# A linear recurrence's gate products: from fp32 operands to three products of fp32r halves

## The chip, the cores and the metric

The kernel runs on one core of a Trainium2 chip. The metric is the device time of one launch in microseconds (us). TensorE (PE) multiplies and also turns tiles round, VectorE (DVE) and ScalarE (ACT) do elementwise work, GpSimd (POOL) does elementwise work more slowly, and SyncE (SP) issues DMAs. Each engine takes its instructions in order and waits on semaphores for the others.

## The reference, cut to what matters

Two blocks follow one another, on 1024 positions of width 1024, all in fp32. The first has two layers. Layer 0 mixes by windowed attention, layer 1 by a gated linear recurrence run in both directions; both add an attention over a memory of 256 rows, and an MLP of width 4096 follows each. The change touches layer 1's recurrence:

```python
def rg_lru(x, wa, ba, wx, bx, lam, reverse):
    r = jax.nn.sigmoid(block_diag_linear(x, wa, ba))
    i = jax.nn.sigmoid(block_diag_linear(x, wx, bx))
    log_a = -LRU_C * r * jax.nn.softplus(-lam)
    a = jnp.exp(log_a)
    u = jnp.sqrt(-jnp.expm1(2.0 * log_a)) * (i * x)
    _, h = lax.associative_scan(_linear_combine, (a, u), axis=1, reverse=reverse)
    return h

p = h @ w_in                                   # xb, gate, memory queries
xc = centred_depthwise_conv(xb, conv_w, conv_b)
y = (rg_lru(xc, wa[0], ba[0], wx[0], bx[0], lam[0], False)
     + rg_lru(xc, wa[1], ba[1], wx[1], bx[1], lam[1], True)) * jax.nn.gelu(gate)
mo = memory_attention(mq, mk, mv)
```

`block_diag_linear` has 8 blocks of 128 x 128. So each of 8 blocks of 128 channels has four small products (r and i, forward and backward) of a 128 x 128 weight with the convolution's output `xc` of 128 x 1024.

## The kernel before

Nearly all of the work is "jobs": a job makes 128 rows of a product over a depth of 1024. Its weights come as one 512 KB tile `wraw` from `wjobs` (SP's queue). They are split into `whi`, their fp32r rounding, and `wlo`, the rest; the activations lie split as `Hhi` and `Hlo`. `job_part` (L536) issues three fp32r matmuls of 128x512, hi by hi, hi by lo and lo by hi, so a job is 48 matmuls into one half of the PSUM tensor `G`. Most jobs' weights are split by POOL (L424, L426).

The recurrence, `lru` on each engine, goes over j = 0 to 7, two jobs for each j: the convolution's input into `G[:, 0]` and the gelu gate's input into `G[:, 1]`. The order is written out by hand.

- PE (L887 on): the job of gate j, then a wait for `xc` (l_xc), for the gate weights `lw` and for ACT's emptying of the PSUM tensor `AUX`; `gates(par, 0)`, the forward pair of products; the job of input j+1; `gates(par, 1)`, the backward pair. A call of `gates` (L879) is four matmuls of 128x512 whose operands `lw` and `xc` are plain fp32.
- DVE (L2084 on): `convolve(j)` (xb at L2085, then L2088 and three of L2090), `low_of` (L2099, a `wlo`), then `behind(j-1)`: i times xc (L2106, two), the expm1 factor (L2109, two), and between them and the rest `gate_of(j)` (L2129) and another `low_of`; then product and scan for each direction (L2115, L2117, L2115, L2119), the sum (L2121) and the product with the gelu gate (L2125).
- ACT (L1467 on): the sigmoids of the backward pair of j-1, six activations of `decays(j-1)` (L1478 to L1480), `gelu(j)` (L1489), a `whi` cast (L1459), two square roots (L1485), the sigmoids of the forward pair of j, the DMA of the next `lw`, another `whi` cast. In this stretch ACT and DVE split the weights, and POOL has no work.

After j = 7 comes the memory attention of layer 1. PE waits there for keys and values `MK` and `MV` (kv_in), which ACT loads from `kv_tiles` (L1171, L1172) while the norm ahead of the recurrence is worked out, and for queries that DVE writes inside `behind(7)` (L1768).

Of the kernel before, what the change touches and what calls it, by code (L numbers as in the profile page):

```python
# [16 lines left out]
F32R = mybir.dt.float32r  # L17
# [5 lines left out]
P = 128  # L23
# [102 lines left out]
def build(nc, xT, memT, pos, wjobs, lru_w, alpha_w, alpha_up, pool_w, vec, const, masks, pair_masks, inv_count,  # L126
          ln_rows, scratch, gate_tiles, kv_tiles, out):
    with ExitStack() as ctx:
# [70 lines left out]
        xb = sb("xb", [P, S + 8], F32, U_AT + 4 * KB)  # L199
        xc = [sb("xc0", [P, S], F32, U_AT + 9 * KB), sb("xc1", [P, S], F32, U_AT + 13 * KB)]  # L200
        decay_c = sb("decay_c", [P, 80], F32, U_AT + 56 * KB)
        decay_k = sb("decay_k", [P, 32], F32, R_AT + 17 * KB - 128)
# [91 lines left out]
        def attn_sems(name):  # L294
# [4 lines left out]
        q_half, q_raw, mq_half, mq_raw = sem("q_half"), sem("q_raw"), sem("mq_half"), sem("mq_raw")  # L299
        trig, swapped, rot_ok, zeroed = sem("trig"), sem("swapped"), sem("rot_ok"), sem("zeroed")  # L300
        k_hi, k_lo, vt, vcopied = sem("k_hi"), sem("k_lo"), sem("vt"), sem("vcopied")
# [6 lines left out]
            sem("l_" + k) for k in ("dec", "xc", "mm", "sig", "exp", "a2", "e", "sq", "ix", "h", "sum", "y"))  # L308
        l_dx, l_de = sem("l_dx"), sem("l_de")
        g_in, g_low, g_lowc, g_z, g_abs, g_min, g_zero = (sem("g_" + k) for k in ("in", "low", "lowc", "z", "abs", "min", "zero"))  # L310
# [51 lines left out]
        def _(sp):  # L362
# [31 lines left out]
            loads(MEM_JOBS // 2 + 1, START["q"] // 2, w_split)  # L394
            sp.wait_ge(zeroed, 2)
            sp.wait_ge(evac["act"], 3 + BASE["k"]["act"])
# [21 lines left out]
        def _(pool):  # L418
# [42 lines left out]
            pool.memset(xb[:, S + 1:S + 3], 0.0).then_inc(pads, 1)  # L461
            split(START["lru"] + 2, START["lru"] // 2 + 1, 0, True)

            pool.wait_ge(w_hi, START["mq1"])
# [51 lines left out]
        def _(pe):  # L516
# [353 lines left out]
            def lru():  # L870


                shift = 1 + BASE["lru"]["dve"] - START["lru"]

                def gates(par, dr):

                    for g in range(2):
                        for c in range(2):
                            mm = pe.matmul(AUX[:, 2 * g + c, :], lw[:, par, 2 * dr + g, :], xc[par][:, c * 512:(c + 1) * 512],  # L879
                                           start=True, stop=True)  # L880
                    mm.then_inc(l_mm, 1)

                def block_of(j, i, par, ahead=True):

                    for q in range(16):
                        next_part(q, j * 2 + (START["lru"] + 1), 1, shift, eng="dve")
                    pe.wait_ge(l_xc, j + 1)  # L887
                    pe.wait_ge(lw_in[par], i * 16 + 16)
                    pe.wait_ge(l_sig, j * 4 + 4)
                    gates(par, 0)  # L890
                    if ahead:
                        for q in range(16):
                            next_part(q, j * 2 + (START["lru"] + 2), 0, shift, eng="dve")
                    else:
                        psum_waits("mq1", 0, 0)
                        job(START["mq1"], 0, Hhi, Hlo, None)
                    pe.wait_ge(l_sig, j * 4 + 6)
                    gates(par, 1)

                psum_waits("lru", 0, 0)  # L900
                job(START["lru"], 0, Hhi, Hlo, (norm_s["lo"], tiles_before("nmix1")))
                sum_squares("nmix1", S)
                with pe.Fori(0, 3) as i:
                    for par in range(2):
                        block_of(i * 2 + par, i, par)
                block_of(6, 3, 0)
                block_of(7, 3, 1, ahead=False)

# [225 lines left out]
        def _(act):  # L1134
# [25 lines left out]
            def norm_mix1():  # L1160

                r = NORMS.index("nmix1")
                for k in range(KT):
                    act.wait_ge(evac["dve"], 3 + BASE["down03"]["dve"] + k)
                    act.activation(Hhi[:, k, :], X[:, k, :], ACT.Copy, scale=vcol("mix_norm", 8 + k)).then_inc(norm_s["hi"], 1)
                    if k >= 2:
                        act.wait_ge(norm_s["acc"], KT * r + k - 1)
                    act.activation(squares_1[:, k % 2, :], X[:, k, :], ACT.Square).then_inc(norm_s["sq"], 1)
                act.dma_start(scratch[0], X[:]).then_inc(x_saved, 16)
                act.wait_ge(norm_s["acc"], KT * r + KT)  # L1170
                act.dma_start(MK[:].rearrange("p a n -> p (a n)"), kv_tiles[0]).then_inc(kv_in, 16)  # L1171
                act.dma_start(MV[:].rearrange("p t a n -> p (t a n)"), kv_tiles[1]).then_inc(kv_in, 16)  # L1172
                act.wait_ge(norm_s["ssq"], r + 1)
                act.activation(rstd_1[:], sums(S), ACT.Sqrt, bias=eps_col, scale=1.0 / D).then_inc(norm_s["r"], 1)
# [270 lines left out]
            def lru():  # L1445
# [45 lines left out]
                def block_of(j, par, jm1, j1, j2):  # L1491

                    if jm1 is not None:
                        sigmoids(jm1, 1 - par, 1)
                        decays(jm1, 1 - par)
                    gelu(j)
                    if j1 is not None:
                        high_of(j * 2 + (L0 + 3), j + (L0 // 2 + 1), 1)
                    if jm1 is not None:
                        roots(jm1)  # L1500
                    sigmoids(j, par, 0)
                    if j1 is not None:
                        input_of(j1, 1 - par)
                    if j2:
                        high_of(j * 2 + (L0 + 4), j + (L0 // 2 + 2), 0)
# [8 lines left out]
                block_of(7, 1, 6, None, False)  # L1514
                sigmoids(7, 1, 1)
                decays(7, 1)
                roots(7)
# [183 lines left out]
        def _(dve):  # L1701
# [105 lines left out]
            def angles():  # L1807
# [11 lines left out]
                for n, (t, quarter) in enumerate(((mixed[:, 3, :], 0.0), (mixed[:, 4, :], 0.25))):  # L1819
# [9 lines left out]
                    dve.wait_ge(trig, n + 1)  # L1829
                dve.memset(partners_k[:], 0.0).then_inc(zeroed, 1)  # L1830
                dve.memset(partners[:], 0.0).then_inc(zeroed, 1)

# [219 lines left out]
            def decay_factors():  # L2052
# [4 lines left out]
                c = decay_k[:, 0:16]  # L2057
                dve.tensor_scalar(s, lam, -1.0, None, ALU.mult).then_inc(l_dx, 1)
                dve.wait_ge(l_dx, 1)
                dve.tensor_tensor(decay_c[:, 0:16], lam, s, ALU.max).then_inc(l_dec, 1)  # L2060
# [14 lines left out]
            def lru():  # L2075
# [4 lines left out]
                dve.nop().then_inc(l_y, 2)  # L2080
                dve.wait_ge(pads, 1)

                def convolve(j, par):
# [5 lines left out]
                    for tap in range(1, 4):  # L2089
                        ins = dve.scalar_tensor_tensor(x, xb[:, tap:tap + S], dcol("conv_w", j + 8 * tap), x, ALU.mult, ALU.add)  # L2090
                        if tap < 3:
                            chain.link(ins)
                        else:
                            ins.then_inc(l_xc, 1)

                def low_of(n, par):
# [34 lines left out]
                def block_of(j, par, jm1, x_ahead=True, g_ahead=True):  # L2131
# [3 lines left out]

                    def between():
                        gate_of(j)
                        if g_ahead:
# [3 lines left out]

                L0 = START["lru"]
                convolve(0, 0)
                gate_of(0)
                low_of(L0 + 3, 1)
# [360 lines left out]
```

## Time and profile before

| what | value |
|---|---|
| median of three runs | 3652.66 us (3648.69 to 3657.25) |
| the profiled execution | 3656.96 us |
| its span, first to last instruction | 3655.2 us |
| PE busy | 3515.4 us, 96% of the span |
| DVE, ACT, POOL busy | 1723.2, 984.6, 1060.7 us |
| the recurrence's eight rounds | about 1380 to 1633 us of the span |

A busy PE is not PE at its peak: a matmul's row gives its own duration, while back to back they overlap, so what a matmul costs is the distance between the starts of two rows. A row with "x8" has several instructions in a run, with the time from the first start to the last end. An fp32 matmul appears as two instructions. PEclk is the granted clock of TensorE, 1.00 for 2.4 GHz and 0.50 for 1.2 GHz.

### The profile page before, as it was taken

How to read it: one execution, taken by the hardware profiler on the slowest of the kernel's cores; microseconds unless marked ns; L12 is line 12 of the kernel's file. 1: busy time of each engine (PE TensorE's matmuls, PEld its weight loads, DVE VectorE, ACT ScalarE, POOL GpSimd, SP SyncE). 2: the span in 40 equal slices, each digit the busy share in tenths (PEclk: the TensorE clock that was granted, in tenths of full speed). 3: DMA queues.
4: the chain of work that ended last, by engine and by line, in shares of the span. 5: the costliest groups of instructions: out<-in, count | busy, mean ns of one | idle time of the engine just before them, and what ended most of it. 6: DMA issues, size and time to landing. Idle time of an engine off the chain costs nothing. (4 is left out here: it accounts for less than half of the span.)

```text
span 3655.2 us, 44517 instructions
## 1 busy us (share of the span) xinstructions
PE 3515.4 (96%) x16494; PEld 2883.7 (79%) x16494; DVE 1723.2 (47%) x1938; ACT 984.6 (27%) x1592; POOL 1060.7 (29%) x588
## 2 busy tenths in 40 slices
PE   7989989999999999979999999999999999999999
PEld 6878878888888886757888888888688888767877
DVE  6346662533434356874254343436535434443444
ACT  3346750201010115753020101012433233202011
POOL 0111033333333330013333333333245354322350
PEclk9999999999999999989999999999999999999999
DMA  5110012111111121110211111111211111111241
GB/s 181 37 34 19 20 38 86 58 52 46 52 46 46 52 80 70 43 55 18 86 58 51 47 46 52 46 50 51 79 58 51 46 61 43 55 43 52 92 133 75
DMA packets 58439, 210.87 MB, mean 58 GB/s; under 512 B 6672, under 2 KB 11280, under 8 KB 56672
## 3 DMA queue, kind: packets, MB, share of 16 engines
q1 hardware_dynamic: 47504, 159.67, 13.4%
q10 hardware_dynamic: 10832, 49.84, 3.7%
q8 instruction: 63, 1.03, 0.1%
q14 instruction: 40, 0.33, 0.0%
HBM read 186.15 MB, written 22.02 MB: 57 GB/s over the span
## 5 line engine op out<-in xcount | busy, mean ns | idle before, releaser
L536 PE MATMUL G<-Hhi,whi 128*128 128x512 f32 x2528 | 1010.5, 400 | 17.0 <-issue 5.1
L536 PE MATMUL G<-Hhi,wlo 128*128 128x512 f32 x2528 | 987.3, 391 | 0.0
L536 PE MATMUL G<-Hlo,whi 128*128 128x512 f32 x2528 | 987.2, 391 | 0.0
L424 POOL CAST whi<-wraw 128x1024 fp32r<-128x1024 f32 (+1 forms) x255 | 266.2, 1044 | 2311.6 <-PE G L536 1096.7
L426 POOL TENSOR_TENSOR wlo<-wraw,whi 128x1024 fp32r<-128x1024 f32 (+1 forms) x255 | 625.3, 2452 | 20.4
L536 PEld LDWEIGHTS G<-Hhi,whi 128*128 128x128 f32 x2528 | 476.6, 189 | 127.4 <-issue 20.2
L536 PEld LDWEIGHTS G<-Hlo,whi 128*128 128x128 f32 x2528 | 476.7, 189 | 101.2 <-issue 5.7
L536 PEld LDWEIGHTS G<-Hhi,wlo 128*128 128x128 f32 x2528 | 476.1, 188 | 100.4
L536 PE MATMUL G<-Uhi,whi 128*128 128x512 f32 x1024 | 398.5, 389 | 0.0
L536 PE MATMUL G<-Uhi,wlo 128*128 128x512 f32 x1024 | 398.5, 389 | 0.0
L536 PE MATMUL G<-Ulo,whi 128*128 128x512 f32 x1024 | 398.5, 389 | 0.0
L2017 DVE TENSOR_TENSOR T<-T 128x1024 f32<-128x1024 f32 x64 | 154.8, 2419 | 442.5 <-ACT Uhi L1431 442.5
L1429 ACT ACTIVATE T<-G 128x1024 f32<-128x1024 f32 x64 | 65.8, 1029 | 1062.1 <-PE G L536 1062.1
L536 PEld LDWEIGHTS G<-Ulo,whi 128*128 128x128 f32 x1024 | 192.2, 188 | 39.9
L536 PEld LDWEIGHTS G<-Uhi,whi 128*128 128x128 f32 x1024 | 192.3, 188 | 39.9
L536 PEld LDWEIGHTS G<-Uhi,wlo 128*128 128x128 f32 x1024 | 192.2, 188 | 39.8
L2031 DVE TENSOR_TENSOR T<-G,r 128x1024 f32<-128x1024 f32 x48 | 58.8, 1224 | 287.1 <-PE G L536 287.1
L2034 DVE TENSOR_TENSOR X<-T,X 128x1024 f32 x48 | 160.5, 3343 | 7.4 <-DVE T L2031 5.7
L480 POOL TENSOR_TENSOR dq<-gq,dec 128x1024 f32<-128x1024 f32 x32 | 94.9, 2967 | 111.8 <-ACT dec L1539 68.1
L777 PE MATMUL AUX<-vals,probsT 128*128 128x64 f32 x704 | 95.4, 271 | 0.0
L777 PEld LDWEIGHTS AUX<-vals,probsT 128*128 128x128 f32 x704 | 91.4, 197 | 0.1
L2020 DVE TENSOR_TENSOR Ulo<-T,Uhi 128x1024 f32 (+1 forms) x64 | 78.4, 1225 | 9.9 <-DVE T L2017 9.8
(341 smaller groups left out, 4759.5 us busy)
## 6 DMA issues: line engine op xcount, KB each, us to landing
wraw<-wjobs SPq DMA_DIRECT2D x292, 512.0 KB, 3.3
scratch<-X ACTq DMA_DIRECT2D x2, 4096.0 KB, 14.0
gate_tiles<-gate_st ACTq DMA_DIRECT2D x16, 512.0 KB, 2.9
T<-gate_tiles ACTq DMA_DIRECT2D x16, 512.0 KB, 3.6
X<-xT ACTq DMA_DIRECT2D x1, 4096.0 KB, 16.4
X<-xT ACTq DMA_DIRECT2D x4, 1024.0 KB, 4.9
X<-scratch ACTq DMA_DIRECT2D x4, 1024.0 KB, 4.9
X<-scratch SPq DMA_DIRECT2D x4, 1024.0 KB, 11.5
```

The source lines that it names most:

```text
L424: pool.tensor_copy(whi[:, par, 0:kt], wraw[:, par, 0:kt]).then_inc(w_hi, 1)
L426: pool.tensor_tensor(wlo[:, par, 0:kt], wraw[:, par, 0:kt], whi[:, par, 0:kt], ALU.subtract)\
L480: pool.tensor_tensor(dq[:], gq[:], dec[:], ALU.mult).then_inc(g_dq, 1)
L536: mm = pe.matmul(G[:, par, cols], w[:, par, k, :], x[:, k, cols], start=(k == 0 and j == 0), stop=(k == kt - 1 and j == 2))
L777: mm = pe.matmul(AUX[:, 3, h * HD:(h + 1) * HD], probsT[:, v % 2, t * P:(t + 1) * P], vals[:, k0 + t, p // 2 * HD:(p // 2 + 1) * HD], star ...
L1429: act.activation(T[:, par, :], G[:, par, :], ACT.Relu).then_inc(evac["act"], 1)
L2017: dve.tensor_tensor(T[:, par, :], T[:, par, :], T[:, par, :], ALU.mult).then_inc(up_sq, 1)
L2020: dve.tensor_tensor(Ulo[:, m, :].rearrange("p a n -> p (a n)"), T[:, par, :], Uhi[:, m, :].rearrange("p a n -> p (a n)"), ALU.subtract).th ...
L2031: dve.tensor_tensor(T[:, par, :], G[:, par, :], r2[:], ALU.mult).then_inc(late_x, 1)
L2034: dve.tensor_tensor(xm, T[:, par, :], xm, ALU.add).then_inc(evac["dve"], 1)
```

## The change

Each of the gates' operands gets two halves. `xc_hi` is the fp32r rounding of `xc`, cast by ACT behind `decays(j-1)` and ahead of `gelu(j)`. `xc_lo` is the rest, subtracted by DVE in `input_low`, as the first thing in `between`, ahead of `gate_of(j)`. `lw_hi` and `lw_lo` are made by POOL for all four gate weights of a block (128x512), for j = 0 once `xc` is there, later once the backward pair of the block before is done. `gates` issues hi by hi, lo by hi and hi by lo for each of its four tiles: 12 fp32r matmuls for 4 fp32 ones. PE waits for both halves ahead of the forward pair.

`xc_hi` and `xc_lo` lie at the address of `MK` and `MV`, so the two loads from `kv_tiles` move from ahead of the recurrence to behind the last sigmoids. The semaphores `zeroed` and `l_dx` are dropped for `pads` and the chain's, with the same order of work.

```diff
@@ gpsimd @@
             split(START["lru"] + 2, START["lru"] // 2 + 1, 0, True)
+            for j in range(8):
+                pool.wait_ge(lw_in[j % 2], j // 2 * 16 + 16)
+                if j:
+                    pool.wait_ge(l_mm, 2 * j)
+                else:
+                    pool.wait_ge(l_xc, 1)
+                pool.tensor_copy(lw_hi[:], lw[:, j % 2]).then_inc(l_ws, 1)
+                pool.wait_ge(l_ws, 2 * j + 1)
+                pool.tensor_tensor(lw_lo[:], lw[:, j % 2], lw_hi[:], ALU.subtract).then_inc(l_ws, 1)
@@ tensor @@
-                def gates(par, dr):
+                def gates(dr):
...
-                            mm = pe.matmul(AUX[:, 2 * g + c, :], lw[:, par, 2 * dr + g, :], xc[par][:, c * 512:(c + 1) * 512],
-                                           start=True, stop=True)
+                            for n, (w, x) in enumerate(((lw_hi, xc_hi), (lw_lo, xc_hi), (lw_hi, xc_lo))):
+                                mm = pe.matmul(AUX[:, 2 * g + c, :], w[:, 2 * dr + g, :], x[:, c * 512:(c + 1) * 512],
+                                               start=(n == 0), stop=(n == 2))
...
-                    pe.wait_ge(l_xc, j + 1)
-                    pe.wait_ge(lw_in[par], i * 16 + 16)
+                    pe.wait_ge(l_ws, j * 2 + 2)
+                    pe.wait_ge(l_xs, j * 2 + 2)
@@ scalar @@
-                act.dma_start(MK[:].rearrange("p a n -> p (a n)"), kv_tiles[0]).then_inc(kv_in, 16)
-                act.dma_start(MV[:].rearrange("p t a n -> p (t a n)"), kv_tiles[1]).then_inc(kv_in, 16)
...
                         decays(jm1, 1 - par)
+                    wait_apart(act, l_xc, j + 1)
+                    act.copy(xc_hi[:], xc[par][:]).then_inc(l_xs, 1)
                     gelu(j)
...
                 sigmoids(7, 1, 1)
+
+                act.dma_start(MK[:].rearrange("p a n -> p (a n)"), kv_tiles[0]).then_inc(kv_in, 16)
+                act.dma_start(MV[:].rearrange("p t a n -> p (t a n)"), kv_tiles[1]).then_inc(kv_in, 16)
                 decays(7, 1)
@@ vector @@
+                def input_low(j, par):
+                    dve.wait_ge(l_xs, j * 2 + 1)
+                    dve.tensor_tensor(xc_lo[:], xc[par][:], xc_hi[:], ALU.subtract).then_inc(l_xs, 1)
...
                     def between():
+                        input_low(j, par)
                         gate_of(j)
```

On DVE, in the loop's body (j odd), ahead of the gelu gate's evacuation; before:

```order
L2108 ISA
L2109 SCALAR_TENSOR_TENSOR lt_103<-lt_103,rg_104 128x1024 [waits l_exp]
L2108 REGISTER_ALU
L2109 SCALAR_TENSOR_TENSOR T<-T,rg_104 128x1024 [waits l_exp]
L2129 ISA [waits job_done]
L2129 TENSOR_TENSOR mixed<-G,rstd_71 128x1024
L2098 REGISTER_ALU [waits w_split]
L2099 TENSOR_TENSOR wlo<-wraw,whi 128x1024 [waits w_hi]
```

and after:

```order
L2132 ISA
L2133 SCALAR_TENSOR_TENSOR lt_107<-lt_107,rg_108 128x1024 [waits l_exp]
L2132 REGISTER_ALU
L2133 SCALAR_TENSOR_TENSOR T<-T,rg_108 128x1024 [waits l_exp]
L2117 REGISTER_ALU
L2118 TENSOR_TENSOR xc_lo<-xc_99,xc_hi 128x1024 [waits l_xs]
L2153 ISA [waits job_done]
L2153 TENSOR_TENSOR mixed<-G,rstd_71 128x1024
L2122 REGISTER_ALU [waits w_split]
L2123 TENSOR_TENSOR wlo<-wraw,whi 128x1024 [waits w_hi]
```

The subtraction that makes xc_lo, with a wait for ACT's cast, now stands between the expm1 factors and the evacuation of the gate's job.

On PE, at the forward pair of j = 5; before:

```order
L536 MATMUL G<-Hhi,wlo 128x512
L887 REGISTER_ALU
L889 ISA [waits lw_in1,l_xc]
L879 MATMUL AUX<-xc_99,lw 128x512 [waits l_sig]
L879 MATMUL AUX<-xc_99,lw 128x512 x3
L551 REGISTER_ALU
L531 REGISTER_ALU [waits evac_dve]
L536 MATMUL G<-Hhi,whi 128x512 [waits w_split]
```

and after:

```order
L553 MATMUL G<-Hhi,wlo 128x512
L905 REGISTER_ALU
L907 ISA [waits l_xs,l_ws]
L897 MATMUL AUX<-xc_hi,lw_hi 128x512 [waits l_sig]
L897 MATMUL AUX<-xc_hi,lw_lo 128x512
L897 MATMUL AUX<-xc_lo,lw_hi 128x512
L897 MATMUL AUX<-xc_hi,lw_hi 128x512
L897 MATMUL AUX<-xc_hi,lw_lo 128x512
```

Four matmuls that waited for xc and lw are now twelve (five of them shown) that wait for the halves.

## Rows read from the trace of the kernel before

**Rows 1.** The page: busy us, share of the span, instructions of each engine.
```profile
PE 3515.4 (96%) x16494; PEld 2883.7 (79%) x16494; DVE 1723.2 (47%) x1938; ACT 984.6 (27%) x1592; POOL 1060.7 (29%) x588
```

**Rows 2.** Windows: us, busy of PE, PEld, DVE, ACT, POOL, granted clock, DMA, GB/s.
```profile
1417.00:1563.00 146.00, 146.00 (x569) 106.61 (x567) 117.55 (x92) 103.94 (x95) 0.00 (x0) 1.00 0.13 45
```

**Rows 3.** Timeline of PE in rounds 0 to 6: start, us, engine, line, what, count.
```profile
1391.57 0.39 PE L536 MATMUL G<-Hlo,whi 128*128 128x512 f32 x1
...
1402.02 0.39 PE L536 MATMUL G<-Hhi,wlo 128*128 128x512 f32 x1
1402.24 3.59 PE L879 MATMUL AUX<-xc,lw 128*128 128x512 f32 x8
...
1405.91 0.40 PE L536 MATMUL G<-Hlo,whi 128*128 128x512 f32 x1
...
1574.16 3.59 PE L879 MATMUL AUX<-xc,lw 128*128 128x512 f32 x8
```

**Rows 4.** Timeline of DVE over one round; in brackets its idle time before.
```profile
1475.31 1.22 DVE L2129 TENSOR_TENSOR mixed<-G,rstd 128x1024 f32 x1
1480.04 1.23 DVE L2099 TENSOR_TENSOR wlo<-wraw,whi 128x1024 fp32r<-128x1024 f32 x1 [3.51 <-ACT whi L1459]
1482.41 1.23 DVE L2115 TENSOR_TENSOR ig<-ig,lt 128x1024 f32<-128x1024 f32 x1 [1.15 <-ACT lt L1485]
...
1492.26 1.22 DVE L2085 TENSOR_TENSOR xb<-G,rstd 128x1024 f32<-128x1024 f32 x1
```

**Rows 5.** Timeline of ACT over the same round.
```profile
1459.83 1.04 ACT L1459 CAST whi<-wraw 128x1024 fp32r<-128x1024 f32 x1 [2.02 <-issue]
1463.36 1.12 ACT L1467 ACTIVATE rg<-AUX,vecs 128x1024 f32<-128x1024 f32 x1 [2.49 <-PE AUX L879]
...
1472.25 1.14 ACT L1480 ACTIVATE rg<-rg,decay_k 128x1024 f32<-128x1024 f32 x1
...
1485.65 1.11 ACT L1467 ACTIVATE ig<-AUX,vecs 128x1024 f32<-128x1024 f32 x1
```

**Rows 6.** Timeline of DVE: the gate's evacuation in rounds 1, 6 and 7.
```profile
1417.26 1.22 DVE L2129 TENSOR_TENSOR mixed<-G,rstd 128x1024 f32 x1
...
1562.33 1.22 DVE L2129 TENSOR_TENSOR mixed<-G,rstd 128x1024 f32 x1
...
1595.32 1.21 DVE L2129 TENSOR_TENSOR mixed<-G,rstd 128x1024 f32<-128x1024 f32 x1
```

**Rows 7.** Timeline of POOL, alone and beside DVE, then DVE's row at that time.
```profile
1347.96 2.40 POOL L426 TENSOR_TENSOR wlo<-wraw,whi 128x1024 fp32r<-128x1024 f32 x1
...
1589.96 3.22 POOL L426 TENSOR_TENSOR wlo<-wraw,whi 128x1024 fp32r<-128x1024 f32 x1
...
1590.88 3.38 DVE L2109 SCALAR_TENSOR_TENSOR lt<-lt,rg 128x1024 f32<-128x1024 f32 x1
```

**Rows 8.** Groups by shape, POOL at half a tile: busy us, mean ns, idle before.
```profile
L426 POOL TENSOR_TENSOR wlo<-wraw,whi 128x512 fp32r<-128x512 f32 x16 | 20.6, 1289 | 1.3
L424 POOL CAST whi<-wraw 128x512 fp32r<-128x512 f32 x16 | 9.8, 611 | 74.1 <-issue 38.5 <-PE G L536 35.6
```

**Rows 9.** Timeline of PE and ACT at the first and last round's waits.
```profile
1384.85 6.65 PE L879 MATMUL AUX<-xc,lw 128*128 128x512 f32 x8 [3.77 <-DVE xc L2090]
...
1605.80 5.40 PE L879 MATMUL AUX<-xc,lw 128*128 128x512 f32 x8 [2.82 <-ACT ig L1467]
...
1611.33 1.11 ACT L1467 ACTIVATE rg<-AUX,vecs 128x1024 f32<-128x1024 f32 x1 [5.58 <-PE AUX L879]
...
1623.20 2.05 PE L631 MATMUL AUX<-MK,T 128*128 128x256 f32 x4 [12.00 <-DVE T L1768]
```

**Rows 10.** Windows, columns as in group 2, at those waits.
```profile
1385.00:1391.00 6.00, 6.00 (x9) 2.46 (x9) 1.97 (x2) 3.27 (x3) 0.00 (x0) 0.51 0.00 0
...
1606.00:1611.00 5.00, 5.00 (x8) 1.84 (x8) 4.97 (x2) 0.00 (x0) 3.07 (x1) 0.67 0.11 38
```

**Rows 11.** The page's DMA issues: KB each, us from issue to landing.
```profile
wraw<-wjobs SPq DMA_DIRECT2D x292, 512.0 KB, 3.3
```

More of the change, by code:

```diff
@@ L200, in build @@
         xc = [sb("xc0", [P, S], F32, U_AT + 9 * KB), sb("xc1", [P, S], F32, U_AT + 13 * KB)]
+        xc_hi = sb("xc_hi", [P, S], F32R, R_AT + 8 * KB)
+        xc_lo = sb("xc_lo", [P, S], F32R, R_AT + 12 * KB)
+        lw_hi = sb("lw_hi", [P, 4, P], F32R, R_AT)
+        lw_lo = sb("lw_lo", [P, 4, P], F32R, R_AT + 2 * KB)
         decay_c = sb("decay_c", [P, 80], F32, U_AT + 56 * KB)
@@ L299, in build @@
         q_half, q_raw, mq_half, mq_raw = sem("q_half"), sem("q_raw"), sem("mq_half"), sem("mq_raw")
-        trig, swapped, rot_ok, zeroed = sem("trig"), sem("swapped"), sem("rot_ok"), sem("zeroed")
+        trig, swapped, rot_ok = sem("trig"), sem("swapped"), sem("rot_ok")
         k_hi, k_lo, vt, vcopied = sem("k_hi"), sem("k_lo"), sem("vt"), sem("vcopied")
@@ L308, in build @@
             sem("l_" + k) for k in ("dec", "xc", "mm", "sig", "exp", "a2", "e", "sq", "ix", "h", "sum", "y"))
-        l_dx, l_de = sem("l_dx"), sem("l_de")
+        l_de = sem("l_de")
+        l_xs, l_ws = sem("l_xs"), sem("l_ws")
         g_in, g_low, g_lowc, g_z, g_abs, g_min, g_zero = (sem("g_" + k) for k in ("in", "low", "lowc", "z", "abs", "min", "zero"))
@@ L394, in _ @@
             loads(MEM_JOBS // 2 + 1, START["q"] // 2, w_split)
-            sp.wait_ge(zeroed, 2)
+            sp.wait_ge(pads, 2)
             sp.wait_ge(evac["act"], 3 + BASE["k"]["act"])
@@ L886, in block_of @@
                         next_part(q, j * 2 + (START["lru"] + 1), 1, shift, eng="dve")
-                    pe.wait_ge(l_xc, j + 1)
-                    pe.wait_ge(lw_in[par], i * 16 + 16)
+                    pe.wait_ge(l_ws, j * 2 + 2)
+                    pe.wait_ge(l_xs, j * 2 + 2)
                     pe.wait_ge(l_sig, j * 4 + 4)
-                    gates(par, 0)
+                    gates(0)
                     if ahead:
@@ L897, in block_of @@
                     pe.wait_ge(l_sig, j * 4 + 6)
-                    gates(par, 1)
+                    gates(1)
                 psum_waits("lru", 0, 0)
@@ L1829, in angles @@
                     dve.wait_ge(trig, n + 1)
-                dve.memset(partners_k[:], 0.0).then_inc(zeroed, 1)
-                dve.memset(partners[:], 0.0).then_inc(zeroed, 1)
+                dve.memset(partners_k[:], 0.0).then_inc(pads, 1)
+                dve.memset(partners[:], 0.0).then_inc(pads, 1)
             def rotate_keys(n, buf):
@@ L2057, in decay_factors @@
                 c = decay_k[:, 0:16]
-                dve.tensor_scalar(s, lam, -1.0, None, ALU.mult).then_inc(l_dx, 1)
-                dve.wait_ge(l_dx, 1)
+                chain.link(dve.tensor_scalar(s, lam, -1.0, None, ALU.mult))
                 dve.tensor_tensor(decay_c[:, 0:16], lam, s, ALU.max).then_inc(l_dec, 1)
@@ L2080, in lru @@
                 dve.nop().then_inc(l_y, 2)
-                dve.wait_ge(pads, 1)
+                dve.wait_ge(pads, 3)
                 def convolve(j, par):
@@ L2144, in lru @@
                 convolve(0, 0)
+                input_low(0, 0)
                 gate_of(0)
```

## The prediction, made before the changed kernel ran

> **What bounds the kernel now.** The page comes first: PE is busy for 96% of the span [rows 1], so time is bought on PE or lost by making it wait. Second, the windows over rounds 1 to 6 of the recurrence: PE is busy for all of the 146 us, at a granted clock of 1.00, DVE for 117.55, ACT for 103.94 and POOL for nothing [rows 2]. Third, the waits within the rounds: PE waits only at the first forward pair (3.77 us, for DVE's xc) and at the last backward pair (2.82 us, for ACT's sigmoid); then 12.00 us to the memory attention [rows 9].
>
> So PE sets the pace, but by how much? PE's round is (1574.16 - 1402.24) / 6 = 28.65 us [rows 3]. DVE's is (1562.33 - 1417.26) / 5 = 29.01 us, from the evacuation of one gate (call its start F) to that of the next [rows 6]. DVE is thus already the slower ring, by 0.36 us a round, and eats up a lead that it had at the start; at the last round PE waits. DVE's 29.01 us hold two waits for ACT, 3.51 and 1.15 us [rows 4], but both come behind F and because of it: ACT's gelu needs F, its cast of whi stands behind the gelu, the square roots behind that. DVE's ring is therefore closed. Work put on it ahead of F isn't absorbed in its idle time, it makes the round longer.
>
> **The products.** Back to back, the fp32r matmuls of a job start (1402.02 - 1391.57) / 46 = 0.227 us apart. A call of gates takes from 1402.24 to the job's second matmul at 1405.91, less one such step: 3.44 us [rows 3]. The twelve new ones have a job's shapes and change weights at each matmul, as a job does: 12 x 0.227 = 2.72 us. That is 0.72 us less per call, 16 x 0.72 = 11.5 us less on PE in all, if PE is what sets the pace.
>
> **The cast on ACT.** xc_hi costs 1.04 us, as the whi cast of the same size [rows 5]. Its place matters more. Count from T0, the start of the backward pair of j-1. The results are there 2.72 us later plus 0.17 for the last one's end and 0.2 for the semaphore (before: 1459.55 to 1463.36, 3.81 for a row of 3.59): the sigmoids start at T0 + 3.1. From the first sigmoid to the end of the last of six decays ACT needs 1472.25 + 1.14 - 1463.36 = 10.0 us [rows 5]. Then the cast, 1.0, and DVE's subtraction, 1.2 (as L2099's 1.23 [rows 4]): xc_lo is ready at T0 + 15.3 at the earliest. PE wants it at T0 + 2.72 + 48 x 0.227 = T0 + 13.6. So even with a DVE that is always free, PE waits for 1.7 us in every round. The changed PE ring is at least 15.3 + 2.72 + 10.9 = 28.9 us, no shorter than before: the products' gain is gone before DVE is looked at.
>
> **The subtraction on DVE.** It stands ahead of F: +1.22 us per round on the ring that is already the longest.
>
> **POOL's halves of lw.** Half tiles take 0.61 us for a cast and 1.29 us for a subtraction [rows 8], 1.9 us per round, on an engine that had nothing to do here. They start when the backward pair is done, and DVE is then in convolve, at the start of its busiest stretch. What is POOL's work worth to DVE? L426 alone takes 2.40 us; beside DVE it takes 3.22, and DVE's L2109 beside it 3.38 where it takes 1.22 otherwise [rows 7]. DVE lost 2.16 us to 2.40 us of POOL's work, a ratio of 0.9: 1.9 x 0.9 = 1.7 us per round. The bounds are 0 (DVE happens to be idle, or reading one operand from PSUM) and (2.16 + 0.82) / 2.40 x 1.9 = 2.4. I take 1.7, as the measured pair has the same operations. The Trainium skill (SBUF — State Buffer, Who interferes with whom) says that DVE with two SBUF inputs and GpSimd share a port as an exclusive lock, so the later one stands still until the first is done. By that rule the price is the full 1.9 us per round and the sum below 1.3 us larger; the rows, where both got longer, lie close to it.
>
> **Round.** DVE ring: 29.01 + 1.22 + 1.7 = 31.9 us, +2.9. The other ring, through PE and ACT, is 28.9 plus what the clock costs. PE will idle for 31.9 - 27.2 = up to 4.7 us ahead of each forward pair. Such waits are followed by the lower clock: after 3.77 us PE was granted 0.51, and a call took 6.65 us for 3.59; after 2.82 us 0.67, and 5.40 [rows 9, 10]. So 1.8 to 3.1 us per round: the second ring is 30.7 to 32.0, about level with DVE's. DVE's 31.9 stands.
>
> **Start.** Round 0: the first forward pair waits for the cast and the subtraction behind the convolution, 1.04 + 1.22 + 0.2 = 2.5 us later than 1384.85; at the lower clock its 12 matmuls take 12 x 0.454 = 5.4 us where the fp32 ones took 6.4. In round 1, ACT's chain from the first backward pair carries the cast and the subtraction into F. F of round 1 comes at 1419.3 instead of 1417.26: +2.0.
>
> **Middle.** Six rounds from F(1) to F(7), +2.9 each: 17.4. POOL's splits for the memory queries, which already stretch the last of them (33.0 us instead of 29.0 [rows 6]), stay as they are.
>
> **End.** Before, the last sigmoids start at 1611.33, 16.0 us after F(7), with a wait of PE and a lowered clock inside [rows 6, 9]. After, PE starts the last forward pair at F(7) and needs 2.72 + 10.9 for the pair and the job, 1.8 for the clock, then 3.1 to the sigmoids: 18.5. +2.5. From there to the first scores it is 11.9 us as before. MK and MV are loaded in this time: a 512 KB load lands in 3.3 us [rows 11], two one after the other in 6.6, under a cover of 11.9. Their move costs nothing; without the cover it would be up to 6.6 us. In front of the recurrence they gave up nothing that PE waited for.
>
> **Sum.** 2.0 + 17.4 + 2.5 = 21.9 us slower. From the profiled execution, 3656.96, that is 3678.9; it ran 4.3 us above the median of the three runs, so against the median, 3652.66, 3674.5. I forecast 3674.
>
> **Rivals.**
> - PE keeps the pace, faster by 11.5 us: 3641. For it: PE is busy all the time in rows 2, and DVE idles for 4.7 us a round. Against it: xc_lo would have to be there 13.6 us after T0, and ACT's chain alone takes 15.3. It decides for this rival if the cast and subtraction pass ahead of part of the decays; nothing in the order does that. Chance 0.06.
> - POOL and the clock cost nothing: the round grows by 1.22, and 2.0 + 7.3 + 0.8 = 10.1: 3663. For it: DVE's first instruction of convolve reads PSUM, and there are short gaps in its chain. Against it: rows 7. Chance 0.18.
> - Both cost their upper bounds: DVE +1.22 + 2.4 = 3.6 a round, end +3.9: 2.0 + 21.7 + 3.9 = 27.6: 3680; more if the low clock lasts past the pair. Chance 0.15.
> - Part of it is absorbed and the result is within 0.2%, some 7.3 us and about what can be told from no change here. It would need DVE's waits for ACT to shrink by 2 us a round, and they come from a chain that the change leaves alone. Chance 0.07.
> - The change does not do what it says, that is, the twelve matmuls take an fp32 pass's 0.43 us each: 5.2 us per call. PE's ring then is 31.4, still below DVE's 31.9, and only the end grows, by 2.4: 3677. It lies in the forecast's own range.
>
> **Numbers.** Forecast as worked out, 0.54; the rest as above. The range from 3660 to 3683 takes in the case without POOL and clock and nearly all of the upper bounds. Slower by over 0.2%: 0.87; within: 0.07; faster: 0.06.
>
> **What would show it.** PE's waits in the rounds, nil before, are for DVE's xc_lo, once per round ahead of the forward pair, 2 to 4 us each, with a granted clock below 1.00 over rounds 1 to 6. A call of gates at the full clock is 2.7 us. F to F is 31 to 33 us. Some convolution or L2125 rows on DVE are longer than before beside POOL's two new rows. MK and MV land before the first scores. It is wrong if xc_lo is ready before the job of gate j ends, if PE waits for POOL's l_ws, or if DVE's round stays at 29 to 30 us.

## The result, and the profile after

| | before | changed |
|---|---|---|
| median, first comparison (four runs each) | 3654.10 us | 3676.98 us |
| ratio, 95% interval | | 1.0061, 1.0049 to 1.0073 |
| median, second comparison (19 and 5 runs) | 3656.49 us | 3672.69 us |
| ratio, 95% interval | | 1.0041, 1.0028 to 1.0054 |
| span of the profiled execution | 3655.2 us | 3676.2 us |

The changed kernel is slower, by 22.9 us in the first comparison and 16.2 us in the second, some 0.4 to 0.6%.

The page of the changed kernel, engines' busy time, which answers to [rows 1]:

```profile
PE 3516.9 (96%) x16558; PEld 2905.0 (79%) x16558; DVE 1735.2 (47%) x1946; ACT 992.7 (27%) x1600; POOL 1077.1 (29%) x604
```

PE's share of the whole span looks the same, and tells nothing of this stretch. The windows over the same 146 us as in [rows 2] do (busy of PE, PEld, DVE, ACT, POOL, granted clock, DMA, GB/s):

```profile
1417.00:1563.00 146.00, 133.74 (x560) 108.59 (x559) 116.88 (x88) 99.48 (x93) 11.00 (x9) 0.95 0.12 41
```

PE was busy for all 146 us; now it is idle for 12.3 of them and its mean clock is 0.95. The waits of PE from 1360 to 1665 us say for what (us in total, times, longest):

```profile
PE AUX L897 <- DVE xc_lo L2118: 19.3, 6, 7.0
PE AUX L648 <- DVE T L1789: 12.0, 1, 12.0
PE AUX L656 <- ACT probs L1281: 10.0, 1, 10.0
PE AUX L897 <- issue: 9.0, 2, 7.2
```

The first row is the new wait, for the low half of xc, with 7.0 us in round 0 and 1.8 to 3.2 us in rounds 1 to 5. The second and third belong to the memory attention and stood there before. The two without a releaser (1.8 and 7.2 us) stand at the same place as the first, the forward pairs of rounds 6 and 7: DVE's subtraction at 1608.37 ends just before the pair starts at 1609.68. Before, the rounds held two waits, 3.77 and 2.82 us [rows 9].

The backward call in round 2, on PE's timeline (it answers to [rows 3]):

```profile
1465.47 0.39 PE L897 MATMUL AUX<-xc_hi,lw_hi 128*128 128x512 f32 x1
1465.70 0.39 PE L897 MATMUL AUX<-xc_hi,lw_lo 128*128 128x512 f32 x1
...
1467.96 0.39 PE L897 MATMUL AUX<-xc_lo,lw_hi 128*128 128x512 f32 x1
1468.19 0.39 PE L553 MATMUL G<-Hhi,whi 128*128 128x512 f32 x1
```

Twelve matmuls take 1468.19 - 1465.47 = 2.72 us, where four fp32 ones took 3.44. So the products are cheaper, as worked out. What the halves cost is on DVE; here is one round (it answers to [rows 4]; in brackets the idle time before):

```profile
1466.89 1.22 DVE L2105 TENSOR_TENSOR xb<-G,rstd 128x1024 f32<-128x1024 f32 x1
1468.31 0.82 DVE L2108 TENSOR_SCALAR xc<-xb,vecs 128x1024 f32<-128x1024 f32 x1 [0.20 <-DVE xb L2105]
1469.27 1.40 DVE L2110 SCALAR_TENSOR_TENSOR xc<-xb,vecs,xc 128x1024 f32<-128x1024 f32 x1 [0.15 <-DVE xc L2108]
1470.82 3.51 DVE L2110 SCALAR_TENSOR_TENSOR xc<-xb,vecs,xc 128x1024 f32<-128x1024 f32 x2 [0.15 <-DVE xc L2110]
...
1479.93 1.22 DVE L2118 TENSOR_TENSOR xc_lo<-xc,xc_hi 128x1024 fp32r<-128x1024 f32 x1
1481.06 1.22 DVE L2153 TENSOR_TENSOR mixed<-G,rstd 128x1024 f32 x1
1485.79 1.23 DVE L2123 TENSOR_TENSOR wlo<-wraw,whi 128x1024 fp32r<-128x1024 f32 x1 [3.51 <-ACT whi L1475]
```

The subtraction takes 1.14 us from start to start. DVE's wait of 3.51 us behind the gate's evacuation F is there unchanged: it swallowed nothing. And here is POOL at that time, and one round later, where the third row is DVE's:

```profile
1468.49 1.10 POOL L477 CAST lw_hi<-lw 128x512 fp32r<-128x512 f32 x1 [30.02 <-PE AUX L897]
1469.67 2.15 POOL L479 TENSOR_TENSOR lw_lo<-lw,lw_hi 128x512 fp32r<-128x512 f32 x1
...
1498.85 1.29 POOL L479 TENSOR_TENSOR lw_lo<-lw,lw_hi 128x512 fp32r<-128x512 f32 x1
1499.42 1.28 DVE L2108 TENSOR_SCALAR xc<-xb,vecs 128x1024 f32<-128x1024 f32 x1 [0.19 <-DVE xb L2105]
```

In the first of the two rounds DVE's convolution is 0.12 + 0.80 = 0.92 us longer than it is alone (1.28 and 2.71), and POOL's subtraction takes 2.15 for 1.29. In the second DVE loses 0.47 us (L2108 takes 1.28 for 0.81), POOL nothing.

F in rounds 1 and 7 (it answers to [rows 6]):

```profile
1419.42 1.22 DVE L2153 TENSOR_TENSOR mixed<-G,rstd 128x1024 f32 x1
...
1609.51 1.21 DVE L2153 TENSOR_TENSOR mixed<-G,rstd 128x1024 f32<-128x1024 f32 x1
```

With the sum of squares ahead of round 0 (its first PE row at 1368.27 before, at 1369.06 now) and the first scores (1623.20 and 1640.16) this cuts the stretch in three:

| part | before | changed | difference | forecast |
|---|---|---|---|---|
| sum of squares to F of round 1 | 48.99 | 50.36 | +1.4 | +2.0 |
| F of round 1 to F of round 7 | 178.06 | 190.09 | +12.0 | +17.4 |
| F of round 7 to the first scores | 27.88 | 30.65 | +2.8 | +2.5 |
| the stretch | 254.93 | 271.10 | +16.2 | +21.9 |

The span grew by 21.0 us: 0.8 lie ahead of the stretch, 16.2 in it, and 4.0 from the first scores to the end, 2036.0 against 2032.0 us. Of the middle part's 12.0 us the first five rounds have 2.1 us each, and the last, from F of round 6 to F of round 7, has 1.7 (34.65 for 32.99).

### The profile page after: what moved, and what is told of

Read it like the earlier page. It is cut to its first block and busy times, and to the rows that moved or that the text cites. A ratio compares the mean times of both kernels' runs of the same rounds, so it can differ in the third digit from the quotient of the medians.

```text
span 3676.2 us, 44697 instructions
## 1 busy us (share of the span) xinstructions
PE 3516.9 (96%) x16558; PEld 2905.0 (79%) x16558; DVE 1735.2 (47%) x1946; ACT 992.7 (27%) x1600; POOL 1077.1 (29%) x604
## 5 line engine op out<-in xcount | busy, mean ns | idle before, releaser
L553 PE MATMUL G<-Hhi,whi 128*128 128x512 f32 x2528 | 1006.3, 398 | 17.4 <-issue 4.8
L431 POOL CAST whi<-wraw 128x1024 fp32r<-128x1024 f32 (+1 forms) x255 | 264.1, 1036 | 2117.3 <-issue 977.4
```

The source lines that it names most:

```text
L431: pool.tensor_copy(whi[:, par, 0:kt], wraw[:, par, 0:kt]).then_inc(w_hi, 1)
L553: mm = pe.matmul(G[:, par, cols], w[:, par, k, :], x[:, k, cols], start=(k == 0 and j == 0), stop=(k == kt - 1 and j == 2))
```

## The experiments

Theory: two closed rings set the round. One is DVE's: the convolution of j up to F, then ACT's gelu, the whi cast, the roots, and back to DVE's products and scans. The other goes through PE: the backward pair, ACT's sigmoids and decays, the cast, the subtraction, the forward pair, a job. The change lengthens both by work on them. A ring is closed when each of its waits is for something that the ring itself set off; a run opens it by moving work off that chain. Rival one: PE sets the pace and what counts is what it multiplies. Rival two: only the wait for xc_lo counts. Rival three: the sum of DVE's work counts, wherever it stands.

In every run the mean round is taken from F of round 1 to F of round 6, and the stretch as above:

| run | round | stretch | median | ratio to before, 95% |
|---|---|---|---|---|
| before | 29.01 | 254.9 | | |
| changed | 31.09 | 271.1 | 3676.98 | 1.0061, 1.0049 to 1.0073 |
| changed_again | 31.10 | 271.6 | 3672.69 | 1.0041, 1.0028 to 1.0054 |
| e3_products_only | 29.02 | 253.3 | 3654.58 | 0.9999, 0.9989 to 1.0008 |
| e1_pool_once | 30.49 | 264.8 | 3669.48 | 1.0043, 1.0027 to 1.0060 |
| e2_sub_once | 29.25 | 255.7 | 3656.72 | 1.0009, 1.0000 to 1.0019 |
| e4_kv_late | 29.02 | 255.2 | 3653.89 | 0.9996, 0.9986 to 1.0006 |
| e5_gate_first | 30.86 | 273.4 | 3677.93 | 1.0074, 1.0058 to 1.0091 |
| e8_early_halves | 30.51 | 264.1 | 3664.95 | 1.0031, 1.0021 to 1.0042 |
| e9_roots_first | 30.35 | 261.7 | 3662.63 | 1.0023, 1.0012 to 1.0034 |
| e7_order_fp32 | 28.61 | 248.7 | 3650.86 | 0.9996, 0.9987 to 1.0006 |
| order_fp32_again | 28.61 | 248.9 | 3653.61 | 0.9996, 0.9988 to 1.0005 |
| e6_order_halves | 27.15 | 241.2 | 3643.05 | 0.9975, 0.9966 to 0.9985 |
| order_halves_again | 27.15 | 240.7 | 3644.98 | 0.9968, 0.9956 to 0.9979 |

### The products alone

```diff
                 pool.wait_ge(l_mm, 2 * j)
...
+                if j:
+                    pool.nop().then_inc(l_ws, 2)
+                    continue
                 pool.tensor_copy(lw_hi[:], lw[:, j % 2]).then_inc(l_ws, 1)
...
-                    pe.wait_ge(l_xs, j * 2 + 2)
+                    pe.wait_ge(l_xs, 2)
+                    pe.wait_ge(l_xc, j + 1)
...
-                    wait_apart(act, l_xc, j + 1)
-                    act.copy(xc_hi[:], xc[par][:]).then_inc(l_xs, 1)
+                    if jm1 is None:
+                        wait_apart(act, l_xc, j + 1)
+                        act.copy(xc_hi[:], xc[par][:]).then_inc(l_xs, 1)
...
-                        input_low(j, par)
                         gate_of(j)
```

> The changed kernel with its twelve fp32r products per call, but the halves of xc and of the gate weights are made once, for block 0, and never again (that work of ACT, DVE and POOL is left out for blocks 1 to 7, so the recurrence's values are not the reference's). PE waits for the convolution as in the kernel before. Theory (DVE's ring sets the round): the distance from one evacuation of the gate to the next stays at 29.0 us, PE gets idle time of 1 to 2 us per round in the place of its saving, and the total is within 3 us of the kernel before, 3651 to 3655. Rival (PE sets the round, the products' 0.72 us per call come through): round 27.2 to 27.5 us, total 3642.

The round is 29.02 us, before's to a hundredth, and the total is before's (0.9999). The saving on PE is there as waiting. PE's waits from 1360 to 1665 us:

```profile
PE AUX L900 <- ACT ig L1487: 9.7, 6, 3.4
PE AUX L900 <- DVE xc_lo L2123: 7.1, 1, 7.1
```

The six waits for ACT's sigmoid, 9.7 us, stand where before had one of 2.8. Sixteen calls at 0.72 us less are 11.5 us on PE; the stretch is 1.6 us shorter than before's, nothing of it shows in the mean round or in the median, and rival one falls. Even with the halves for nothing the change would have gained nothing in this order.

### POOL's share

Only the edit to POOL's loop from the experiment above.

> The changed kernel, but POOL makes the gate weights' halves only for block 0; for the others it only signals (left out: those halves, so the values are not the reference's). It prices POOL's work beside DVE. By the forecast's 1.7 us per round, seven rounds give 12 us: 3665. By the profile of the changed kernel, where the round is 31.06 us against 29.01 + 1.14 for the subtraction, POOL costs 0.9 us per round: 6 us, 3671, and the round is 30.15 us. If POOL costs nothing the time stays at 3677.

3669.5, and the stretch is 6.3 us shorter than the changed kernel's, as the changed kernel's profile had it and half of what I had forecast. That price rests on one profile of each kernel: the medians are of different comparisons, 14.7 us above before here and 22.9 and 16.2 us above it for the changed kernel, so they don't settle it. Nor is it the same in all rounds. The five rounds up to F of round 6 give 3.0 of the 6.3 us, 0.6 a round, and the last round alone 2.7 (31.92 for 34.65), where POOL's splits for the memory queries now meet other rows of DVE. The round is 30.49, 0.3 above what was expected. It alternates between 30.2 and 31.0, and DVE's timeline shows why:

```profile
1476.51 1.23 DVE L2136 SCALAR_TENSOR_TENSOR T<-T,rg 128x1024 f32<-128x1024 f32 x1 [0.80 <-ACT rg L1499]
1477.65 1.22 DVE L2121 TENSOR_TENSOR xc_lo<-xc,xc_hi 128x1024 fp32r<-128x1024 f32 x1
```

In the longer rounds DVE waits for the last of ACT's decays: there the ring through PE is the later one. PE's waits before the two forward pairs were:

```profile
1448.11 0.79 PE L900 MATMUL AUX<-xc_hi,lw_hi 128*128 128x512 f32 x1 [2.72 <-DVE xc_lo L2121]
...
1479.14 0.49 PE L900 MATMUL AUX<-xc_hi,lw_hi 128*128 128x512 f32 x1 [2.02 <-DVE xc_lo L2121]
```

The pair behind the wait of 2.72 us ran slowly (its first row takes 0.79 us, with a granted clock of 0.66 from 1448 to 1453 us, against 0.49 at 1.00 from 1479 to 1484). PE was then late, the sigmoids were late, and DVE waited. The next wait, of 2.02 us, came without that loss. That the wait brought the lower clock is read from the order of the rows; no run shows it by itself.

### DVE's subtraction

```diff
-                        input_low(j, par)
                         gate_of(j)
...
-                    pe.wait_ge(l_xs, j * 2 + 2)
+                    pe.wait_ge(l_xs, j + 2)
```

> The changed kernel, but DVE makes xc_lo only for block 0; PE then waits for ACT's cast alone (left out: the other subtractions, so the values are not the reference's). Theory (DVE's ring with the subtraction ahead of the gate's evacuation): the round loses 1.14 us, from 31.06 to 29.9, 8 us in all: 3669. Rival (the ring through PE, ACT's decays and the cast is what binds): PE's wait ends with the cast instead, the round is 28.9 us plus the lowered clock's 0 to 2 and the total between 3665 and 3677.

More than either expected: 3656.7, the round 29.25. Take the round apart: 31.09 - 1.14 = 29.95 was my expectation. The other 0.7 is POOL and the lower clock: PE's longest wait over rounds 1 to 6 is now 1.21 us, and its matmuls behind the waits take 0.50 us at most. With PE ahead of DVE again, the backward pair ends earlier against DVE's round, and POOL's two instructions meet other work:

```profile
1460.92 1.51 DVE L2149 TENSOR_TENSOR mixed<-rg,mixed 128x1024 f32 x1
1462.36 1.21 DVE L2105 TENSOR_TENSOR xb<-G,rstd 128x1024 f32<-128x1024 f32 x1
1463.77 0.81 DVE L2108 TENSOR_SCALAR xc<-xb,vecs 128x1024 f32<-128x1024 f32 x1 [0.20 <-DVE xb L2105]
1464.74 1.28 DVE L2110 SCALAR_TENSOR_TENSOR xc<-xb,vecs,xc 128x1024 f32<-128x1024 f32 x1 [0.15 <-DVE xc L2108]
```

beside POOL's

```profile
1460.48 0.88 POOL L477 CAST lw_hi<-lw 128x512 fp32r<-128x512 f32 x1 [25.69 <-PE AUX L897]
1461.44 2.15 POOL L479 TENSOR_TENSOR lw_lo<-lw,lw_hi 128x512 fp32r<-128x512 f32 x1
```

Only L2149 is longer, by 0.29 us (1.23 alone), and POOL bears the rest, 2.15 for 1.29. 29.01 + 0.29 = 29.3 is the round measured. At the end F to the first scores is 26.84 us, 3.8 less than in the changed kernel, since the last forward pair doesn't wait any more for the subtraction. So the parts aren't a sum: the subtraction by itself is 1.14 us a round, and with PE made to wait for it POOL's work falls onto the convolution and the lower clock appears. What I named "the subtraction" in the expectation was the first of three effects.

### The loads of keys and values alone

In the kernel before:

```diff
-                act.dma_start(MK[:].rearrange("p a n -> p (a n)"), kv_tiles[0]).then_inc(kv_in, 16)
-                act.dma_start(MV[:].rearrange("p t a n -> p (t a n)"), kv_tiles[1]).then_inc(kv_in, 16)
                 act.wait_ge(norm_s["ssq"], r + 1)
...
                 sigmoids(7, 1, 1)
+                act.dma_start(MK[:].rearrange("p a n -> p (a n)"), kv_tiles[0]).then_inc(kv_in, 16)
+                act.dma_start(MV[:].rearrange("p t a n -> p (t a n)"), kv_tiles[1]).then_inc(kv_in, 16)
                 decays(7, 1)
```

> The kernel before with one edit: keys and values for the memory attention are loaded behind the last sigmoids, as in the changed kernel. Forecast: 0 us (3654), both land before the first scores, 12 us after those sigmoids. Rival: they land late, or the two issues hold up ACT's decays: up to 6.6 us, 3661.

0.9996, and the stretch is 255.2 for 254.9. ACT issues both while its first sigmoid runs, and the first scores still wait for DVE's queries, not for the load:

```profile
1611.88 1.11 ACT L1465 ACTIVATE rg<-AUX,vecs 128x1024 f32<-128x1024 f32 x1 [5.58 <-PE AUX L879]
1611.92 0.33 ACTq L1514 DMA_DIRECT2D MK<-kv_tiles  x1
1612.29 0.46 ACTq L1515 DMA_DIRECT2D MV<-kv_tiles  x1
```

The move costs nothing.

### The gate's evacuation first

```diff
-                        input_low(j, par)
                         gate_of(j)
+                        input_low(j, par)
```

> The changed kernel with two calls exchanged on DVE: the gate's evacuation (and what ACT does on it) goes ahead of the subtraction that makes xc_lo. Same work. Theory (work ahead of the evacuation lengthens DVE's ring, work behind it falls into DVE's wait of 3.5 us for ACT's cast of whi): DVE's ring is 29.0 + 0.9 for POOL = 29.9 us. But xc_lo comes 1.1 us later, so the ring through PE is 30.1 us plus the lowered clock, and that one binds: round 30.2 to 31, total 3671 to 3677. Rival (DVE's total work counts, not its place): round 31.06 us, 3677.

3677.9, round 30.86: inside the theory's span, and too near to the rival's 31.06 and 3677 to decide between them. It gains 3.4 us from F of round 1 to F of round 7 and loses 5.3 behind it, where xc_lo is late: the last forward pair starts 4.6 us after F, for 0.2 in the changed kernel.

### One ring opened, then the other, then both

The first opens the ring through PE: cast between the decays of the two directions, subtraction behind the two products i times xc (`middle` casts xc_hi, `first` subtracts xc_lo).

```diff
                         act.activation(r, r, ACT.Tanh, scale=c).then_inc(l_exp, 1)
+                        if dr == 0 and middle:
+                            middle()
...
                         dve.tensor_tensor(i[:, dr], i[:, dr], xc[par][:], ALU.mult).then_inc(l_ix, 1)
+                    if first:
+                        first()
```

> The changed kernel with the other ring opened: ACT casts xc_hi between the two directions' decays and DVE subtracts xc_lo behind the products i times xc, so the halves are there before PE wants them. The square roots stay behind the gelu. Theory (two rings): the ring through PE opens, DVE's stays closed with 29.0 + 1.14 us and some 0.3 for POOL: round 30.2 to 30.9, PE waits for ACT's sigmoids and not for xc_lo, 2 to 6 us off: 3671 to 3675. Rival (PE's wait for xc_lo is what costs, as the kernel without the subtraction seems to say): round near 29.2, total near 3657.

The round is 30.51 and stays between 30.3 and 30.4 in four of five rounds, where 29.01 + 1.14 is 30.15; in the other, of 31.1 us, DVE loses 0.91 us beside POOL. But one thing didn't come as expected: PE still waits for xc_lo, since DVE, the slower of the two, comes to the subtraction late. So this run doesn't take away the wait that rival two is about. What speaks against rival two is DVE's side: over 1420 to 1560 us its waits for other engines are the two old ones behind F and none is for PE or for anything behind the forward pair, so PE's wait follows from DVE's ring and doesn't lengthen it. The first row is PE's wait, the others are DVE's:

```profile
PE AUX L897 <- DVE xc_lo L2124: 9.4, 4, 2.9
DVE wlo L2129 <- ACT whi L1475: 17.5, 5, 3.5
DVE ig L2147 <- ACT lt L1507: 5.7, 5, 1.1
```

In total it is 10.1 us above before, against 16.2 for the changed kernel in the comparison before it; the expected 3671 to 3675 was too high.

The second opens DVE's ring: the roots ahead of the gelu, and the gate weights' wlo later (`later`).

```diff
+                    if jm1 is not None:
+                        roots(jm1)
                     gelu(j)
                     if j1 is not None:
                         high_of(j * 2 + (L0 + 3), j + (L0 // 2 + 1), 1)
-                    if jm1 is not None:
-                        roots(jm1)
...
                         chain.link(dve.tensor_tensor(i[:, dr], i[:, dr], lt[dr][:], ALU.mult))
+                        if dr == 1 and later:
+                            later()
```

> The changed kernel with one of the two rings opened: ACT takes the square roots ahead of the gelu, and DVE makes the gate weights' wlo behind the second product. The cast of xc_hi stays behind the decays. Theory (two rings): DVE's ring falls to about 27.5 us, the ring through PE, the decays, the cast and the subtraction stays at 28.9 us and binds, PE waits 1.7 us for xc_lo in each round, too short for the lower clock; round 28.9 to 29.3, against 31.06: 12 to 15 us off, 3662 to 3665. Rival (only DVE's ring matters): PE's 27.2, as in the kernel with both opened, 3648.

3662.6, as expected, and the waits have changed hands. DVE over 1420 to 1560 us:

```profile
DVE xb L2105 <- PE G L553: 14.9, 5, 3.7
DVE T L2133 <- ACT rg L1496: 3.5, 4, 0.9
```

DVE has time left (up to 3.7 us a round) and waits for PE's job and ACT's decays; PE waits for xc_lo. That is the second ring by itself, and rival three falls: DVE's work is the same as in the changed kernel, whose median in the same comparison is 10.1 us higher. Two of the six rounds from F of round 1 to F of round 7 take 29.5 and 29.2 us, the 28.9 to 29.3 expected; the other four take 30.8 to 31.1. In three of them the granted clock falls below 1.00 (0.83 from 1470 to 1480 us); the fourth is the last round, with POOL's splits for the memory queries. I had taken PE's wait to be too short for the lower clock, and it wasn't: the clock fell behind waits of 1.98, 1.97 and 1.98 us, though not behind one of 1.99 us (at 1411.84).

Both together:

> The changed kernel in another order, with the same work: ACT casts xc_hi between the decays of the two directions and takes the square roots ahead of the gelu; DVE subtracts xc_lo behind the products i times xc, and the gate weights' wlo behind the second product with the root. Theory (two closed rings, both opened by this order): xc_lo is there about 12 us after the backward pair's start, ahead of PE's 13.6; DVE's ring has 24 us of work, 1.1 for the subtraction, 0.9 for POOL and about 1 of waits, some 27; PE's 27.2 us sets the round. From 31.06 that is 3.8 us a round, seven rounds, and the end unchanged: about 3648 to 3652, at or below the kernel before. Rival (DVE's work is the limit whatever the order): the round stays above 29 us and the total above 3660.

The round falls to 27.15 us, which is PE's 96 + 24 matmuls at 0.227 us (27.2). The windows, this kernel:

```profile
1417.00:1563.00 146.00, 146.00 (x646) 120.99 (x645) 136.05 (x103) 118.88 (x111) 17.73 (x10) 1.00 0.14 47
```

PE busy throughout at 1.00, DVE busy for 136 us of 146. It is the fastest kernel of the study. The same order with fp32 gates and no halves:

> The kernel before, fp32 gates and no halves, with the order of the kernel that opens the rings (square roots ahead of the gelu on ACT, the gate weights' wlo behind the second product on DVE). Theory: PE's own 28.65 us sets every round, its wait of 2.8 us at the last call and the lowered clock behind it go: 3 to 5 us below the kernel before, about 3650. If the products' gain comes through in the reordered kernel with halves, that one must be below this one by up to 16 x 0.72 = 11.5 us, less what its start costs (2 us). Rival: no gain, 3654.

Round 28.61 us, which is PE's round of before. So in this order PE sets the pace in both, and now the products count: 28.61 - 27.15 = 1.46 us a round, two calls of 0.72 us.

### The three again

> The changed kernel once more, beside the two reordered ones. In its first profile the stretch from the recurrence's sum of squares to the first scores is 16.2 us longer than before, while the median of its runs is 22.9 us higher. If the rest is a lasting effect behind the recurrence (lower clock in the memory attention: 2036.0 us from the first scores to the end against 2032.0), it comes again and the ratio stays at 1.006. If it was one execution's luck, the stretch is 16 us longer again and the tail is near 2032.

> The reordered kernel with halves once more: round 27.2 us; 8 to 13 us below the kernel before (its profile has the stretch 13.7 us shorter, its median was 8.6 us lower). Which of the two comes again tells how far one profile's stretch stands for the median.

> The reordered kernel with fp32 gates once more: round 28.6 us; 1 to 6 us below the kernel before, and 7 to 8 us above the reordered kernel with halves, by the stretches of their profiles (248.7 and 241.2 us).

The profiles repeat to within 0.6 us of stretch, and the medians less well. The reordered kernel with halves is 11.5 us below before in this comparison (8.6 in the first), and 8.6 us below the one with fp32 gates (7.8 in the first; by the stretches 8.2 and 7.5). The one with fp32 gates has a stretch 6 us shorter than before's, both times, and a ratio of 0.9996, both times, with intervals that reach down to 4.8 us of gain. Where the rest of its 6 us goes isn't settled.

For the changed kernel the tail from the first scores to the end is 2035.0 us this time (2036.0 the first time and, before, 2032.0). That isn't shown to be the change's doing: the two profiles of the reordered kernel with fp32 gates, which has no halves, have tails of 2031.9 and 2035.1 us, as far apart. The 117 us from the first scores on, before and then in the changed kernel:

```profile
1623.20:1740.20 117.00, 101.43 (x528) 83.64 (x528) 53.79 (x149) 41.16 (x137) 34.81 (x20) 0.93 0.09 32
1640.16:1757.16 117.00, 100.88 (x524) 83.40 (x525) 53.48 (x148) 41.18 (x137) 33.47 (x20) 0.91 0.09 32
```

PE is busy for 101.43 and 100.88 us of them, at a mean clock of 0.93 and 0.91. No run was made on the tail alone, and its cause stays open.

## Why the prediction was right or wrong

The direction and the size of the total hold: 3674 was forecast, 3676.98 and 3672.69 were measured. That the first comparison lies so near, 22.9 us slower where 21.9 was forecast, is in part luck: the recurrence itself is 16.2 us slower, one term of the sum was clearly too large, and some 4 us behind the recurrence, which the sum didn't have and no run ties to the change, made up for part of it.

- **What bounds the kernel: right.** PE's saving is 0.72 us a call and doesn't come through. The run with the products alone shows this by itself: round 29.02, median unchanged.
- **The subtraction, ahead of F: right.** 1.14 us for the 1.22 taken, and the wait of 3.51 us behind F unchanged.
- **POOL's halves, 1.7 us a round: wrong, the term was too large.** Six rounds grew by 12.0 us; 6 x 1.14 = 6.8 is the subtraction, and 5.2 us, 0.9 a round, is POOL and the clock. The rows show DVE losing 0.9 us in some rounds and 0.4 to 0.5 in others, and without POOL's halves the mean round is 0.6 us shorter and the whole stretch 6.3. The step that failed is "a ratio of 0.9", DVE's time for each us of POOL's: I took it from a pair in which POOL had started first and DVE came second. Here POOL was held up as well (2.15 us for 1.29, 1.10 for 0.61), and part of its time lies beside DVE's xb, which reads PSUM and took its usual 1.22 us. The Trainium skill (SBUF — State Buffer, Who interferes with whom) has a rule for both: whoever issues first gets the shared port, and a DVE instruction with at most one SBUF input doesn't contend, unless it runs in a two-port mode. The trace agrees for xb; L2108, whose row has a single tensor input, took 1.28 us for 0.81 beside POOL's subtraction, so by that rule it would run in such a mode; no run here shows the mode. The price of 1.9 us, which I drew from the rule by letting DVE always be the loser, was further off than mine.
- **The last round: wrong.** POOL's splits for the memory queries were to "stay as they are". The round from F(6) to F(7) was 32.99 us before, is 34.65 now, and 31.92 without POOL's halves, so what DVE loses to the splits moves with the order.
- **The other ring and the clock: right in kind.** PE waits ahead of each forward pair, 1.8 to 3.2 us in rounds 1 to 6 and 7.2 in round 7. Two of those six waits (3.15 us each) are followed by the lower clock at once (0.59 and 0.50 in the windows below), the 1.77 us one by a later fall. What was forecast at 1.8 to 3.1 us in every round came to 1.5 and 2.6 us behind those two (the calls from 1450.38 and 1512.05 took 4.20 and 5.28 us for 2.72), and to nothing behind the waits of 2.01 and 2.18 us. It decided one round of six, of 32.1 us, where DVE waited 0.74 us for ACT.

```profile
1450.00:1454.00 4.00, 3.62 (x10) 2.94 (x11) 1.27 (x2) 2.52 (x3) 0.00 (x0) 0.59 0.00 0
...
1512.00:1517.00 5.00, 4.95 (x12) 3.89 (x13) 1.49 (x2) 3.83 (x4) 0.00 (x0) 0.50 0.00 0
```

- **Start and end:** +1.4 for 2.0 and +2.8 for 2.5.
- **Keys and values: right,** nothing (the run with the loads moved alone).
- **Not in the sum:** 3 to 4 us behind the recurrence in both profiles, with no cause shown. The recurrence itself is 16.2 us slower, not 21.9.
- **The rivals.** "PE keeps the pace" was dismissed for the right reason, since xc_lo can't be there in time in this order; the run with both rings opened shows what it takes for it to be true. "POOL and the clock cost nothing", +10.1, is 6.1 us from the stretch's 16.2, hardly further than the forecast's 21.9, and had a chance of 0.18. The rival of twelve matmuls at 0.43 us was priced wrongly: its ring of 31.4 us counts the dearer call once, and both calls lie on that ring, so by its own terms it is 28.9 + 2 x 2.48 = 33.9 us, above DVE's 31.9. It didn't come: the twelve took 2.72 us.
- **The signs:** waits for xc_lo, the mean clock of 0.95, the call of 2.7 us and the longer convolution rows came as named. PE's waits of 1.8 to 3.2 us begin a little under the 2 us named, and F to F, 30.6 to 32.1 us up to F of round 6, a little under the 31.

## What to carry to other kernels

An engine that is busy all the time may be one that is just not yet late. Compare the periods of the rings, here 28.65 us on PE and 29.01 on DVE, before counting a saving; waits inside a ring that are caused by the ring itself hide nothing. When a cheaper product needs its operands made, what counts is where the making stands: the same instructions cost 16 us in one order and, in another, let the product's gain of 1.46 us a round through.

## What the runs showed of the hardware

DVE and POOL got in each other's way in both directions. The same POOL subtraction of 128x512 took 1.29 or 2.15 us, and with the cast cost DVE 0.29, 0.47 or 0.92 us a round, by which of DVE's instructions it met.

The length of a wait of PE alone didn't tell whether the clock would fall. Here are two forward pairs, the first in the changed kernel, the second in the one with the gate's evacuation first, behind waits of the same length:

```profile
1512.05 0.79 PE L897 MATMUL AUX<-xc_hi,lw_hi 128*128 128x512 f32 x1 [3.15 <-DVE xc_lo L2118]
...
1483.08 0.49 PE L897 MATMUL AUX<-xc_hi,lw_hi 128*128 128x512 f32 x1 [3.16 <-DVE xc_lo L2118]
```

The granted clock was 0.50 from 1512 to 1517 us in the one, and 1.00 from 1483 to 1488 us in the other. Behind waits of 2.01 and 2.18 us the changed kernel ran at the full clock; with the roots first, a pair behind 1.98 us (at 1503.48) began with a row of 0.75 us.
